# Moving gates into the first stage's mixers, and finer masks, norm products and value weights, in an eight-core decoder trunk

**Profile.** The page is one execution under the profiler, slowest core; times in us unless marked ns, Lnnn a source line. Parts: engine busy times, 40 slices in busy tenths (PEclk is TensorE's granted clock), DMA queues, the critical chain, the costliest instruction groups (busy, mean ns, idle before and its releaser), DMA issues.

```text
span 4481.9 us, 63710 instructions; the slowest of 8 cores (4475.8 to 4481.9 us)
## 1 busy us (share of the span) xinstructions
PE 4189.7 (93%) x20328; PEld 1918.3 (43%) x20328; DVE 2430.0 (54%) x4487; ACT 1904.9 (43%) x3024; POOL 381.4 (9%) x726
## 2 busy tenths in 40 slices
PE   5699899989999999998999999999899998999998
PEld 2244444434444444443444444444444444444443
DVE  4656455564555545545555555555465554655534
ACT  5534553235533454334543355433554335532323
POOL 1000000000001000000000100100001000000000
PEclk9899999999999999999999999999999999999999
DMA  7245444444445433443344533445334443444453
GB/s 146 29 65 76 65 69 70 71 74 71 67 66 81 71 66 62 73 79 66 68 73 71 87 57 62 76 70 89 58 61 77 71 77 60 77 67 70 75 101 87
DMA packets 114593, 325.30 MB, mean 73 GB/s; under 512 B 12512, under 2 KB 12896, under 8 KB 112224
## 3 DMA queue, kind: packets, MB, share of 16 engines
q0 software_dynamic: 103968, 302.20, 42.3%
q1 hardware_dynamic: 10304, 19.04, 1.3%
HBM read 614.95 MB, written 8.39 MB: 139 GB/s over the span
## 4 chain that ended last, share of the span: by engine, by line
PE 82%; DVE 7%; ACT 5%; issue 4%; DMA 1%; DVEq 0%; ACTq 0%; SPq 0%; POOLq 0%
PE bank L625 58%; PE bank L726 19%; PE bank L644 3%; DVE h L959 2%; DVE hT L959 2%; DMA wpages<-wst 1%; DMA xT_sb<-xT 0%; ACT bank L886 0%; DVE bank L1200 0%; DVE xT_sb L1196 0%; ACT L859 0%; PE bank L673 0%; ACT L822 0%; ACT tmp L810 0%; ACT L810 0%
## 5 line engine op out<-in xcount | busy, mean ns | idle before, releaser
L625 PE MATMUL bank<-hT,wpages 128*128 128x512 bf16 x6656 | 1589.0, 383 | 1.0 <-DVE xT_sb L1208 1.0
L625 PE MATMUL bank<-h,wpages 128*128 128x512 bf16 x5120 | 1205.3, 385 | 25.6 <-DVE xT_sb L1196 16.1
L625 PEld LDWEIGHTS bank<-hT,wpages 128*128 128x128 bf16 x6656 | 654.1, 99 | 788.9 <-issue 26.9
L726 PE MATMUL bank<-aT,wpages 128*128 128x512 bf16 x4096 | 948.1, 381 | 29.2 <-ACT aT L892 29.2
L625 PEld LDWEIGHTS bank<-h,wpages 128*128 128x128 bf16 x5120 | 501.5, 99 | 634.1 <-issue 77.8
L595 POOL DMA_DIRECT2D wpages<-wst x720 | 380.2, 530 | 4031.2 <-PE bank L625 2813.7
L726 PEld LDWEIGHTS bank<-aT,wpages 128*128 128x128 bf16 x4096 | 398.4, 98 | 504.9 <-issue 51.3
L1208 DVE TENSOR_TENSOR xT_sb<-bank,xT_sb 128x512 f32<-128x512 f32 x512 | 351.8, 688 | 304.9 <-PE bank L726 303.6
L880 ACT ACTIVATE tmp<-bank 128x512 f32<-128x512 f32 x384 | 228.5, 597 | 641.1 <-PE bank L625 639.2
L892 ACT ACTIVATE aT<-bank 128x512 bf16<-128x512 f32 x512 | 305.3, 596 | 388.3 <-DVE bank L1200 361.4
L625 PE MATMUL bank<-zT,wpages 128*128 128x512 bf16 x1536 | 394.1, 379 | 0.0
(11 more groups left out here) (123 smaller groups left out, 3237.2 us busy)
## 6 DMA issues: line engine op xcount, KB each, us to landing
wpages<-wst POOLq DMA_DIRECT2D x288, 512.0 KB, 5.8
wpages<-wst POOLq DMA_DIRECT2D x192, 384.0 KB, 4.5
wpages<-wst POOLq DMA_DIRECT2D x224, 256.0 KB, 5.4
wpages<-wst POOLq DMA_DIRECT2D x16, 1024.0 KB, 9.3
yT<-tmp SPq DMA_DIRECT2D x32, 256.0 KB, 2.1
xT_sb<-xT SPq DMA_DIRECT2D x8, 512.0 KB, 18.2
xT_sb<-xT SPq DMA_DIRECT2D x2, 2048.0 KB, 25.3
tmp<-wsgT SPq DMA_DIRECT2D x4, 256.0 KB, 6.0
```

The costliest lines, as they stand in the source:

```text
L625: m = e.matmul(out=b[:, :], lhsT=w[:, kc, c0:c0 + 128], rhs=rhs[:, kc, tsl(tb)], start=(kc == 0), stop=(kc == nk - 1))
L726: m = e.matmul(out=b[:, :], lhsT=w[:, kc, c0:c0 + 128], rhs=aT[:, kc, tsl(a["tb"])], start=(kc == 0), stop=(kc == 7))
```

**Starting point.**

| | before |
|---|---|
| median of 3 runs | 4484.38 us (4482.37 to 4485.24) |
| profiled execution | 4483.41 us, span of its slowest core 4481.9 us |
| spans of the 8 cores | 4475.8 to 4481.9 us, granted clock 0.972 to 0.974 |
| PE busy | 4189.7 us (93%) |
| DVE busy | 2430.0 us (54%) |
| ACT busy | 1904.9 us (43%) |
| weight loads (software queue) | 302.20 MB, 42.3% of the span on 16 DMA engines |
| chain that ended last | PE 82%, DVE 7%, ACT 5%, issue 4%, DMA 1% |

**Reference program.**

```python
D_MODEL, BATCH, SEQ, DEPTH = 1024, 8, 2048, 4     # W = 512, D_FF = 4096
for l in range(DEPTH):
    h = rms_norm(x, g_mix[l])
    p = h @ w_in[l]                                   # 9*512 + 3*1024 columns
    q, fp, iv, go, bg, cg, xc, u, v, gates = jnp.split(p, offsets, axis=-1)
    o_a = hgrn2_mix(q, fp, iv, go, lbs[l], g_hgrn_out[l])    # gated linear recurrence, chunks of 64
    o_b = short_conv_mix(bg, cg, xc, w_conv[l])              # bg * causal_conv3(cg * xc)
    o_c = spatial_gating_mix(u, v, sg_ln_g[l], sg_ln_b[l], w_sg[l], b_sg[l])
                                                             # gelu(u) * (masked w_s @ LN(gelu(v)) + b)
    z = jnp.stack([o_a, o_b, o_c], axis=2)
    y = jnp.einsum('bsnw,nwd->bsnd', z, w_branch[l])
    gate = jax.nn.sigmoid(gates).reshape(B, S, 3, D)
    x = x + jnp.sum(gate * y, axis=2) @ w_o[l]
    h2 = rms_norm(x, g_ffn[l])
    x = x + jnp.square(jax.nn.relu(h2 @ w_ff1[l])) @ w_ff2[l]
return rms_norm(x, g_final)
```

**Patch.** In the first stage the fills are ordered by token block: spatial gating and convolution of block 0 first, then those of block 1, and between the latter 16 "egate" units, the gates n = 1 and n = 2 (convolution and spatial gating) of block 0 for all 8 output blocks. Their sums go into a buffer that the MLP uses later, and the gates of the first stage that are left start from it. The blocks of weights that both token blocks use are loaded a second time (names with "+"). Every third fill request of the first stage takes one unit more. In the other stages of a first half, the unit sgw (mask product, bias rows) moves from before step 0 of the recurrence to behind it, and the clearing of the state moves to the first iv unit. The norm product n1h becomes 16 units of one column block each, two behind each of eight output projection units. The value weights iv and sgv, blocks of 4096 columns, become four blocks of 1024 each.

```diff
-    bs = {"iv": 4096, "sgv": 4096}
+    bs = {}
+    for q in range(4):
+        bs["iv%d" % q] = 1024
+        bs["sgv%d" % q] = 1024
...
+for _nm in list(BSZ):
+    BOFF[_nm + "+"], BSZ[_nm + "+"] = BOFF[_nm], BSZ[_nm]
...
+    again = lambda tb: "+" if alone and tb else ""
...
     def fills():
+        if not alone:
...
+            return
         for g in range(4):
+            yield from gelus(g, 0)
+        yield from spatial(0, 4)
         for cc in range(4):
+            yield from convs(cc, 0)
+        early = [(dc, n) for dc in range(8) for n in (1, 2)]
+        late = [f for g in range(4) for f in gelus(g, 1)] + list(spatial(4, 8)) + [f for cc in range(4) for f in convs(cc, 1)]
+        for k, f in enumerate(late):
+            yield f
+            while early and (16 - len(early)) * len(late) < 16 * (k + 1):
+                dc, n = early.pop(0)
+                yield lambda dc=dc, n=n: P.add("egate", i, "PP", "GW%d%d+" % (dc, n), dc=dc, n=n, tb=0)
     fl = fills()
 
+    asked = [0]
+
     def fill(n=1):
-        for _ in range(n):
+        asked[0] += 1
+        for _ in range(n + (1 if alone and asked[0] % 3 == 0 else 0)):
...
-    if i % NHALF == 0:
+    if alone:
         yield lambda: P.add("sgw", i, "P")
     for s in range(8):
...
+        if s == 0 and i % NHALF == 0 and not alone:
+            yield lambda: P.add("sgw", i, "P")
...
         for dc in range(8):
-            for n in (1, 2, 0):
-                for tb in range(NTB):
+            for n, tb in [(0, 0), (1, 1), (2, 1), (0, 1)] if i == 0 else [(n, tb) for n in (1, 2, 0) for tb in range(NTB)]:
...
-            lead = 12
+            lead = 10
             for f in back[:2]:
                 f()
             P.add("n1rs", nx, "F", tb=1)
-            for f in back[2:4]:
+            hs = [lambda tb=tb, kc=kc: P.add("n1h", nx, tb=tb, kc=kc) for tb in range(NTB) for kc in range(8)]
+            for j, f in enumerate(back[2:lead]):
                 f()
-            front[0]()
-            for f in back[4:8]:
-                f()
-            front[1]()
-            for f in back[8:lead]:
-                f()
+                for g in hs[2 * j:2 * j + 2]:
+                    g()
...
     @block.gpsimd
...
-            if k == 1:
+            if k == 4:
                 pool.wait_ge(*at("xload", 0, 0, 3))
-            elif k == 6:
+            elif k == 9:
                 pool.wait_ge(*at("xload", 0, 1, 3))
...
     @block.vector
...
+            elif u.kind == "iv" and a["tt"] == 0 and h == 0:
...
+                e.memset(ap=Sst[:], constant=0.0).then_inc(*sig("S", ("S0", l)))
+                e.memset(ap=halo[:], constant=0.0).then_inc(*sig("zc", ("halo", l, 0)))
...
+            elif u.kind == "egate":
+                dc, n = a["dc"], a["n"]
+                k = dc * 2 + n - 1
+                b = full(u, 1)
+                dve.wait_ge(*at("gx", k))
+                dve.wait_ge(*at("h1", 0, 1))
+                if n == 1:
+                    e.scalar_tensor_tensor(out=early[dc], in0=gx[k % 2], scalar=1.0, in1=b[:, :], op0=ALU.add, op1=ALU.mult).then_inc(
+                        *sig("macc", fr(u, 1), ("gxfree", k), ("part1", dc)))
+                else:
...
+                    e.scalar_tensor_tensor(out=mx, in0=gx[k % 2], scalar=1.0, in1=b[:, :], op0=ALU.add, op1=ALU.mult).then_inc(
+                        *sig("macc", fr(u, 1), ("gxfree", k), ("mx", dc)))
+                    dve.wait_ge(*at("mx", dc))
+                    e.tensor_tensor(out=early[dc], in0=early[dc], in1=mx, op=ALU.add).then_inc(*sig("macc", ("part2", dc)))
```

More of the change, by code:

```diff
@@ L71, in _pack_weights @@
         wi = w_in[l]
-        put("iv", _tile_cols(wi, ar(1024, 1536)))
-        put("sgv", _tile_cols(wi, ar(4096, 4608)))
+        for q in range(4):
+            put("iv%d" % q, _tile_cols(wi, ar(1024, 1536))[:, 2 * q:2 * q + 2])
+            put("sgv%d" % q, _tile_cols(wi, ar(4096, 4608))[:, 2 * q:2 * q + 2])
         for g in range(4):
@@ L135, in __init__ @@
         self.banks = []
-        self.page = None
-        self.land = 0
+        self.pages = []
         self.at = None
-        self.fresh = False
 class Plan:
@@ L162, in add @@
             self.uses[b] += 1
-        if blk is not None:
-            self.blocks.setdefault((i, blk), []).append(u)
+        for nm in [] if blk is None else [blk] if isinstance(blk, str) else blk:
+            self.blocks.setdefault((i, nm), []).append(u)
         self.units.append(u)
@@ L173, in place @@
         loads = []
-        for (i, nm), us in sorted(self.blocks.items(), key=lambda b: b[1][0].at):
+        for (i, nm), us in sorted(self.blocks.items(), key=lambda b: (b[1][0].at, b[0][1])):
             n = BSZ[nm]
@@ L183, in place @@
                 free[p] = us[-1].at
-            us[0].fresh = True
             for u in us:
-                u.page, u.land = s, landed[s]
-            loads.append((behind, us[0].at, i // NHALF, nm, s))
+                u.pages.append((s, landed[s], u is us[0]))
+            loads.append((behind, us[0].at, int(nm[3 if nm[0] == "s" else 2]) if nm[:2] in ("iv", "sg") else 0, i // NHALF, nm, s))
         self.loads = sorted(loads)
+IV = ["iv%d" % q for q in range(4)]
+SGV = ["sgv%d" % q for q in range(4)]
@@ L191, in mixers @@
 def mixers(P, i, alone):
     P.roles["P"] = [0, 1, 4, 5, 6, 7] if alone else [0, 1, 4]
-    def fills():
-        for g in range(4):
-            for tb in range(NTB):
[L200 to L207, removed]
-        for cc in range(4):
-            for tb in range(NTB):
-                for w in range(3):
-                    yield lambda cc=cc, tb=tb, w=w: P.add("conv", i, "P", "cv%d%d" % (cc, w), cc=cc, tb=tb, w=w)
+    again = lambda tb: "+" if alone and tb else ""
@@ new lines, in gelus, with spatial, convs @@
+    def gelus(g, tb):
+        yield lambda: P.add("u", i, "P", "u%d" % g + again(tb), g=g, tb=tb)
+    def spatial(t0, t1):
+        for tt in range(t0, t1 + 1):
+            if tt < t1:
+                yield lambda tt=tt: P.add("sgv", i, "P", [b + again(t0) for b in SGV], tt=tt)
+            if tt > t0:
+                yield lambda tt=tt: P.add("m1", i, "P", tt=tt - 1)
+            if tt < t1:
+                yield lambda tt=tt: P.add("sgr", i, tt=tt)
+    def convs(cc, tb):
+        for w in range(3):
+            yield lambda w=w: P.add("conv", i, "P", "cv%d%d" % (cc, w) + again(tb), cc=cc, tb=tb, w=w)
@@ new lines, in fills @@
+    def fills():
+        if not alone:
+            for g in range(4):
+                for tb in range(NTB):
+                    yield from gelus(g, tb)
+            yield from spatial(0, 8)
+            for cc in range(4):
+                for tb in range(NTB):
+                    yield from convs(cc, tb)
+            return
+        for g in range(4):
+            yield from gelus(g, 0)
+        yield from spatial(0, 4)
+        for cc in range(4):
+            yield from convs(cc, 0)
[6 more added lines that the diff above has]
+                yield lambda dc=dc, n=n: P.add("egate", i, "PP", "GW%d%d+" % (dc, n), dc=dc, n=n, tb=0)
@@ L229, in mixers @@
     for tt in range(4):
-        yield lambda tt=tt: P.add("iv", i, "P", "iv", tt=tt)
+        yield lambda tt=tt: P.add("iv", i, "P", IV, tt=tt)
     yield proj(1, 0)
@@ L238, in mixers @@
     yield one("c2", 0)
-    yield lambda: P.add("iv", i, "P", "iv", tt=4)
+    yield lambda: P.add("iv", i, "P", IV, tt=4)
     yield one("c3", 0)
-    yield lambda: P.add("iv", i, "P", "iv", tt=5)
+    yield lambda: P.add("iv", i, "P", IV, tt=5)
     yield one("c4", 0)
-    yield lambda: P.add("iv", i, "P", "iv", tt=6)
+    yield lambda: P.add("iv", i, "P", IV, tt=6)
     yield one("c5", 0)
-    yield lambda: P.add("iv", i, "P", "iv", tt=7)
+    yield lambda: P.add("iv", i, "P", IV, tt=7)
     yield one("c6", 0)
     yield one("c7", 0)
-    if i % NHALF == 0:
+    if alone:
         yield lambda: P.add("sgw", i, "P")
@@ L355, in make_plan @@
         for dc in range(8):
-            for n in (1, 2, 0):
[L357 to L364, removed]
+            for n, tb in [(0, 0), (1, 1), (2, 1), (0, 1)] if i == 0 else [(n, tb) for n in (1, 2, 0) for tb in range(NTB)]:
+                P.add("gate", i, "GG", "GW%d%d" % (dc, n), dc=dc, n=n, tb=tb)
+                k += 1
+                if i == 0 and k % 2 == 1 or i > 0 and k % 3 == 2:
+                    q = k // 2 if i == 0 else k // 3
+                    P.add("n1sq", nx, kc=q % 8, tb=q // 8)
+                if k == (18 if i == 0 else 27) and nx < NST:
+                    P.add("n1rs", nx, "G", tb=0)
         if nx < NST:
             back = list(rest(P, i))
-            front = [lambda tb=tb: P.add("n1h", nx, tb=tb) for tb in range(NTB)] + list(mixers(P, nx, False))
-            lead = 12
+            front = list(mixers(P, nx, False))
+            lead = 10
             for f in back[:2]:
@@ L371, in make_plan @@
             P.add("n1rs", nx, "F", tb=1)
-            for f in back[2:4]:
-                f()
-            front[0]()
```

(98 more changed lines are left out.)

10 lines of the change are left out of this document (4 added, 6 removed).

**Outcome.** Change in run time: -1.5%.

| | before | after |
|---|---|---|
| time | 4484.6 us (4482.37 to 4485.24) | 4414.19 and 4414.95 us |
| ratio, 95% interval | | 0.9845 (0.9821 to 0.9868) |
| span of the profiled execution, slowest core | 4481.9 us (core 5) | 4412.7 us (core 2) |
| PE busy, core 5 | 4189.7 us | 4162.1 us |
| DVE busy, core 5 | 2430.0 us | 2429.1 us |

The kernel is 1.55% faster, 69 us by the spans.

What follows compares the result with a forecast made beforehand. The prediction took TensorE to bound the kernel, with idle time in the first stage. Its terms, 28 + 24 + 12 = 64 us, led to 4420 us; it stated 4422 us, range 4385 to 4460.

Steps and rivals of the forecast that it cites:

- first stage: First mixers: 41 us of gates move into TensorE's idle time there, 13 us given back, net 28 us saved.
- mask product: Later stages: moved behind the first mixer step, it removes a 38.8 us wait in three stages; 24 us taken as gain.
- value weights in quarters: Later stages: loading the value weights in quarters takes away 12 of the 18.0 us of TensorE's DMA waits.
- Norm products in pieces I take as zero: Later stages: cutting the norm products into pieces was given a gain of zero.
- I give back 13 us: First mixers: 16.5 us of new DVE operations ahead of chain links and a stiffer TensorE order cost 13 us.
- Doubled loads: First stage: weights loaded twice add 11.1 MB, 70 us of DMA engines only a third busy; should fit.

**Why the prediction came out right in its sum and wrong in its terms.**

The prediction was 4422 us with a range of 4385 to 4460, and 4414 to 4415 us were measured. That the sum came out was luck: 38 us too few were put on the stages 1, 3, 5 and 7 (12 forecast, 50 measured), 21 too many on the first stage (28 and 7) and 12 too many on the stages 2, 4 and 6 (24 and 12). Only the mask product was nearly right as a mechanism. (A stage is measured here from the last gate product of the one before it to its own first gate.)

**The main cause was put down as a side term.** The prediction took 12 us for the value weights in quarters, most of the 18 us of waits that the list of waits showed for their load. The measured outcome, 69 us, comes for the most part, 50 us, from stages 1, 3, 5 and 7, and the main cause there is the end of one wait in each of them, that of PE for the value weights of spatial gating: with the value weights in quarters alone, the kernel was 0.84% faster (about 38 us) and those four stages were 40.7 us shorter, with the other waits within 3.2 us of before. With the mask product moved alone, nothing changed in stages 3, 5 and 7 but the pages that the plan hands to the loads; their wait ended too, and they were 28.4 us shorter (31.6 with the values cut). The term was mis-sized by a factor of three, for two reasons that rows of before could have shown. The window began at 600 us and left out the fourth wait of 6.6 us. And the wait costs more than its length: PE's granted clock falls to half (1.2 instead of 2.4 GHz) in the wait of 6.3 us in stage 3 and stays there when the load has landed, 14 matmuls in 5 us against 28 in the next 5. The Trainium skill, in "TensorE: Matmul & The Clock Gate", section "What's actually happening", describes these same two levels, set by how busy the array has lately been; by that rule, a late load is paid for twice. The trace agrees: with the values alone cut, the four stages lost 22.4 us of idle time and 18.3 us because the same matmuls took less time, which is half of the 36.7 us by which PE's work at half clock fell (72.6 to 35.9 us). Some 18 of these 36.7 us stood right behind the four waits for the load. In stage 3 the others stood behind two shorter waits, of 2.5 and 4.3 us, that kept their length, and no run shows why the clock was down for less time there once the load's wait was gone.

**"Norm products in pieces I take as zero" is where the prediction failed most.** That part alone made the kernel 1.04% faster, 47 us, 49.9 of them in stages 1, 3, 5 and 7. It changes no weights, but it shifts the list (the pieces, and the mixers' beginning two entries earlier, were not tried apart), and with that the pages that a whole block of value weights gets. Before, in those stages, the last user of those pages stood 16 matmuls (3.4 us) ahead of the first use of weights whose load takes 8.9 us; with the norm products in pieces it stood about 105 or more ahead, and the wait was gone; in stage 2 it stood 17 ahead, and a wait of 4.3 us appeared that had not been there. The remaining gain over the cut weights in those stages, 9 us, is 3 us of idle time (at the unit m1 of stage 3 the wait fell from 4.3 to 1.2 us, at the unit `at` it rose from 4.8 to 8.3) and 6 us of busy time, with 21 us of work at half clock instead of 36.

**So the parts are not additive, and the prediction added them.** Alone, values, norm products and mask product gain 38, 47 and 45 us, 130 together, and all of them with the early gates 69. With the value weights put back whole in the kernel after, it took 4417.5 us, 2.9 us more, with 6.2 us more in the first stage of the slowest core and 3.1 us less in the others: once the list is another one, cutting them adds nothing later on. The 6.2 us come with a wait of 8.7 us for the second load of these weights, for which that plan leaves 12 matmuls. Most of the gain belongs to one wait that any of three edits ends.

**Mask product: the mechanism was right, the size too large in the full change.** The prediction said that PE's wait of 12.9 us for the mask product in stages 2, 4 and 6 shrinks to one of 4.8 us at the next unit that needs the same chain of VectorE, for 24 us. With the mask product moved alone it did that, but for 2.1 us that stay at the mask product itself, and the three stages were 19.1 us shorter. In the full change they are 12.2 us shorter: the mixers there begin two entries of the list earlier, PE comes to the unit `at` of the first step 4.7 us sooner than with the mask product moved alone, and waits 8.2 us for the chain and 4.1 us for the mask, where with the norm products in pieces and the mask product in its old place it waited 15.4 us.

**First stage: 28 us were forecast, 7 came.** The prediction moved 41 us of gates into the first mixers and gave back 13. The step that failed is "I give back 13 us": that filling PE's idle time costs only the 16.5 us of new VectorE work, in part. The gates behind the mixers did get 41.4 us shorter (122.1 to 80.7 us), as the 41 us of the prediction said. But the mixers got 34.3 us longer (1.9 of it a longer first wait for the input), and PE in them, from 60 us on, stayed idle for nearly as long as before, 57.3 against 63.6 us. PE's wait for the recurrence's chain, 42.3 us in the prediction, is 37.6 us within these mixers and was 40.8 after. Every engine goes through its units in the order of one plan, and PE's idle time at the unit `at` is only where the step happens to show it. With one of the two extra fills of each step moved from before the unit om to behind c3, that wait fell by 14.6 us, the one at m1 rose by 13.9, and the mixers ended within 2 us of where they had. With the ScalarE and VectorE work of the early gates left out and their matmuls kept, the mixers were 13.5 us shorter: that is what this work costs, close to the 13 us that the prediction gave back. Of the further 20.8 us all but the 1.9 of the input come with the matmuls, the order by token block or the extra fills, and the prediction had none of it; which of them was not settled. The Trainium skill, in "PSUM — Partial Sum Buffer", section "Engine vs sequencer instructions", says that the queues of ScalarE and VectorE are strictly first in, first out and that matmuls begin and end in program order. The two runs above agree with it, as a new unit delays what stands behind it in the list: moving a fill changed which unit waits and not the mixers' length, and taking the gates' work off the two queues made the mixers 13.5 us shorter.

**Doubled loads.** The prediction held that 11.1 MB more would fit beside the mixers. They did: the software queue carried 11.5 MB more (302.20 to 313.74 MB), the DMA share from 60 to 300 us rose from 0.34 to 0.57, and PE waited for no load there. What fits is a matter of each load and not of the sum: with the value weights whole the same stretch had one wait of 8.7 us.

**What to carry to other kernels.**

Where a planner hands out buffers by the order of a list, compare for each large load the work between the last user of its buffer and its own first use with the time that it takes to land; an edit anywhere in the list can make or end such a wait in stages that it does not touch, so the gains of single edits must not be added. Price a wait of TensorE with the matmuls at half clock behind it. Idle time of one engine inside a recurrence is room for other work only if the recurrence is not delayed by that work on any of the engines that it passes through: measure the length of its steps, not the size of one wait.

**What the runs showed of the hardware.**

A wait of 6.3 us for a load was followed by about 5 us at a granted clock of 0.56, and ending such waits, with all else unchanged, saved 40.7 us in four stages, of which 22.4 us were idle time and 18.3 us the same matmuls at a higher granted clock (72.6 us of work at half clock before, 35.9 after). In the kernel before, mean granted clocks were 0.972 to 0.974, in the kernel after 0.98, and 27.6 us of the 69 us are PE's busy time on the same 20328 matmuls of core 5 (4189.7 to 4162.1 us). A load of 1 MB of bf16 from float32 took 8.9 us from issue to landing with nothing else on the queue.
